# Moving the segment border of a fused attention, delta-rule and expert kernel behind the normed rows

**Profiler page.** How to read it: one execution, slowest core, us unless ns; L and a number is a source line. 1 busy time by engine, 2 the same in 40 slices (tenths; PEclk the granted TensorE clock), 3 DMA queues, 4 the chain that set the end, 5 groups by cost and what they waited for, 6 DMA issues and landing times. The chain is left out here.

```text
span 3747.3 us, 36754 instructions
## 1 busy us (share of the span) xinstructions
PE 2189.7 (58%) x11089; PEld 1220.4 (33%) x11089; DVE 2156.3 (58%) x6671; ACT 360.7 (10%) x649; POOL 2091.2 (56%) x2078
## 2 busy tenths in 40 slices
PE   6899866566567465644664565555663333434455
PEld 4666654433455142413332332323241000100111
DVE  4333687746767785577656775577656554444400
ACT  2322110110110110001000100010000000000000
POOL 1000147456536566666666666566666767776665
PEclk9999977786768677767776676767676555655677
DMA  8514389789859899999999999899989999999998
GB/s 281 153 61 114 103 294 354 249 295 396 309 186 353 304 339 396 366 345 345 382 400 342 338 369 403 337 349 349 399 325 346 379 359 373 365 380 357 368 374 308
DMA packets 418957, 1203.40 MB, mean 321 GB/s; under 512 B 63345, under 2 KB 139970, under 8 KB 416834
## 3 DMA queue, kind: packets, MB, share of 16 engines
q0 software_dynamic: 294912, 1073.87, 76.0%
q1 hardware_dynamic: 41842, 83.00, 6.1%
q10 hardware_dynamic: 82000, 44.08, 4.2%
HBM read 1179.80 MB, written 21.00 MB: 320 GB/s over the span
## 5 line engine op out<-in xcount | busy, mean ns | idle before, releaser
L1023 POOL DMA_INDIRECT U<-in_expert_u,eidx x1024 | 1042.9, 1018 | 570.5 <-issue 286.8
L2131 DVE CUSTOM_DVE_ANT_0 U<-U,h1c 128x512 f32<-128x512 f32 x1368 | 872.9, 690 | 478.1 <-DMA U<-in_expert_u,eidx 344.9
L1032 POOL DMA_INDIRECT V<-in_expert_v,eidxT x704 | 718.0, 1020 | 447.1 <-POOLq L1030 223.3
L1380 PE MATMUL bank<-V,ZH 128*32 128x512 f32 x3200 | 602.8, 838 | 607.6 <-DMA V<-in_expert_v,eidxT 478.7
L1380 PEld LDWEIGHTS bank<-V,ZH 128*32 128x32 f32 x3200 | 120.3, 136 | 979.2 <-issue 974.0
L2120 DVE CUSTOM_DVE_ANT_0 U<-U,h1c 128x1024 f32<-128x1024 f32 x256 | 304.3, 1225 | 80.8 <-DMA U<-in_expert_u,eidx 58.4
L1197 PE MATMUL bank<-arena,wq 128*128 128x128 f32 x1856 | 264.4, 297 | 44.8 <-issue 32.9
L317 PE MATMUL bank<-V,U 128*128 128x387 f32 (+2 forms) x896 | 265.6, 455 | 10.6 <-PEq L315 10.4
L1197 PEld LDWEIGHTS bank<-arena,wq 128*128 128x128 f32 x1856 | 245.1, 210 | 70.1 <-issue 69.2
L1380 PE MATMUL bank<-arena,ZH 128*32 128x512 f32 x512 | 139.9, 980 | 201.4 <-DMA arena<-in_expert_v,eidxT 141.9
L1054 POOL COPY eidx<-eidx_n 128x128 uint32<-128x128 uint32 x8 | 2.9, 366 | 407.4 <-POOLq L1053 407.4
(11 more groups left out here) (305 smaller groups left out, 2911.4 us busy)
## 6 DMA issues: line engine op xcount, KB each, us to landing
arena<-in_w_out SPq DMA_DIRECT2D x56, 512.0 KB
U<-in_w_in ACTq DMA_DIRECT2D x36, 512.0 KB
U<-in_expert_u,eidx POOLq DMA_INDIRECT x1024
V<-in_expert_v,eidxT POOLq DMA_INDIRECT x800
raw<-proj_dram SPq DMA_DIRECT2D x8, 1344.0 KB
wq<-in_w_query SPq DMA_DIRECT2D x4, 2048.0 KB, 17.0
proj_dram<-U ACTq DMA_DIRECT2D x33, 192.0 KB
arena<-in_w_query SPq DMA_DIRECT2D x6, 1024.0 KB
```

The source lines that it names most:

```text
L1023: pool.indirect_dma_start(U[:, c % NU, :], None, expert_u[0], rows(ap=eidx[:, e, c:c + 1], axis=0)).then_inc(g_u[c % NU], 16)
L1032: pool.indirect_dma_start(v_rows[r][:, c % 4, :], None, expert_v[0], rows(ap=eidxT[:, e, token:token + 1], axis=0)).then_inc(g_v[2 * r + c ...
L1380: last = nc.tensor.matmul(acc_ps[NSTEP * j:NSTEP * j + NSTEP, 512 * n:512 * n + 512], Zb[:, at - i:at - i + NSTEP], buf[j][:, 512 * n:512 ...
L2131: ins = nc.vector.tensor_tensor_reduce(out=U[:, c % NU, lo:lo + D // 2], in0=U[:, c % NU, lo:lo + D // 2], in1=rows[:, lo:lo + D // 2], sc ...
```

**Old kernel.**

- median of 3 runs: 3778.0 us (3762.27 to 3780.11)
- the profiled execution: 3749.22 us, span 3747.3 us
- TensorE matmul / weight load busy: 2189.7 us (58%) / 1220.4 us (33%)
- VectorE busy: 2156.3 us (58%)
- ScalarE busy: 360.7 us (10%)
- GpSimd busy (2,048 indirect DMAs, about 1.02 us each): 2091.2 us (56%)
- DMA: 1203.40 MB, mean 321 GB/s; 1073.87 MB of it by the indirect gathers
- mean granted TensorE clock: 0.737

**Reference program.**

```python
q = jnp.einsum('bsd,de->bse', h, w_query).reshape(B, S, PEER_HEADS, 2, PEER_QUERY_DIM // 2)
scores = jnp.einsum('bshpd,hpnd->bshpn', q, sub_keys)
s_top, i_top = lax.top_k(scores, K)                       # K = 16
cand = (s_top[..., 0, :, None] + s_top[..., 1, None, :]).reshape(B, S, PEER_HEADS, K * K)
best, ci = lax.top_k(cand, K)
expert = i1 * N_KEYS + i2
gates = jax.nn.softmax(best, axis=-1)
...
def block(args):                                          # 128 tokens
    xt, et, gt = args
    u = jnp.take(expert_u, et, axis=0)
    act = jax.nn.gelu(jnp.einsum('tkd,td->tk', u, xt), approximate=False) * gt
    return jnp.einsum('tk,tkd->td', act, jnp.take(expert_v, et, axis=0))
```

**Change tried.** The segment border now lies behind piece 22. In the mixed stretch and in the loop a segment does pieces 0 to 22 of the tile two ahead, later in the segment than before; pieces 23 to 36 of that tile open the next segment, ahead of pieces 37 to 49. So segment T-2, which had only pieces 37 to 49 beside it, now has 23 to 49. The arena is in use in it at first, so the V ring of tile T-3 has two rings for its first 12 steps and four after. The turned index list of piece 48 goes to another PSUM bank for tiles 2 and up, since the mixing of the next tile now uses bank 0 beside it. TensorE waits for h1T at the start of a segment.

```diff
--- before.py
+++ after.py
@@ -45,6 +45,7 @@
 
 
 MIXED_RING = [i % 2 for i in range(NSTEP)]
+WIDER_RING = [i % 2 if i < 12 else i % 4 for i in range(NSTEP)]
 LAST_RING = [i % 4 for i in range(NSTEP)]
 NRING = 4
 HEADS_UP = 31
@@ -83,18 +84,15 @@
 LATE_MIX = phase(list(range(9, 23)) + list(range(31, 37)),
                  [1, 2, 4, 5, 7, 8, 9, 10, 12, 12, 13, 14, 15, 17, 25, 26, 27, 28, 29, 30])
 LATE_MIX_PE = tensor_phase(LATE_MIX, **route_phase(18, 2), n35=31)
-NEXT_MIX = phase(list(range(23)) + list(range(31, 37)),
-                 [31, 33, 34, 35, 36, 37, 38, 39, 40, 41, 42, 43, 44, 45, 46, 47, 48, 49, 49, 51, 53, 54, 55,
-                  62, 63, 63, 63, 63, 63])
-NEXT_MIX_PE = tensor_phase(NEXT_MIX, **route_phase(57, 2))
-FIRST_TAIL = phase(range(37, 50), [33, 34, 38, 40, 42, 44, 46, 48, 50, 52, 54, 60, 61])
-FIRST_TAIL_PE = {48: 60, 49: 62}
-MIX = phase(list(range(23)) + list(range(31, 37)),
-            [7, 9, 11, 13, 15, 17, 19, 21, 23, 25, 27, 29, 31, 33, 35, 36, 37, 39, 39, 41, 43, 45, 47,
-             55, 57, 59, 60, 62, 63])
-MIX_PE = tensor_phase(MIX, **route_phase(49, 1))
-TAIL = phase(range(37, 50), [1, 3, 10, 14, 18, 20, 22, 26, 28, 30, 32, 50, 52])
-TAIL_PE = {48: 51, 49: 54}
+NEXT_MIX = phase(range(23), [31, 32, 34, 35, 36, 38, 39, 40, 42, 43, 44, 46, 47, 48, 50, 51, 52, 53, 53, 56, 57, 59, 61])
+NEXT_MIX_PE = tensor_phase(NEXT_MIX)
+FIRST_TAIL = phase(range(37, 50), [33, 34, 38, 40, 41, 43, 45, 46, 48, 49, 50, 51, 55])
+FIRST_TAIL_PE = {48: 54, 49: 56}
+MIX = phase(range(23), [23, 25, 27, 29, 31, 33, 35, 36, 38, 39, 41, 42, 44, 45, 47, 48, 50, 51, 51, 54, 57, 59, 61])
+MIX_PE = tensor_phase(MIX)
+TAIL = phase(range(31, 50), [14, 16, 18, 19, 21, 22, 24, 26, 28, 30, 32, 34, 36, 38, 40, 42, 44, 46, 54])
+TAIL_PE = tensor_phase({}, **route_phase(8, 1), n35=24, n48=53, n49=55)
+TAIL_ACT = {26: TAIL_PE[26], 30: TAIL_PE[30], 39: TAIL[39]}
 SUM_AT, ROWS_AT = 4, 6
 CONVS = range(6, 18)
 NCHUNK = 22
@@ -136,7 +134,9 @@
 
 def ring_of(t, i):
 
-    return LAST_RING[i] if isinstance(t, int) and t >= T - 3 else MIXED_RING[i]
+    if isinstance(t, int) and t >= T - 3:
+        return WIDER_RING[i] if t == T - 3 else LAST_RING[i]
+    return MIXED_RING[i]
 
 
 def units_beside(n):
@@ -752,6 +752,10 @@
         def lists_for(t):
 
             return lists_of[0 if isinstance(t, int) and t == 0 else 1]
+
+        def ids_ps(t):
+
+            return banks[0][:, 2 * P:3 * P] if isinstance(t, int) and t < 2 else g[3][:, 0:P]
 
         def streamed(t):
 
@@ -937,15 +941,16 @@
             if isinstance(t, int) and t == 0:
                 return 32 * (4 * (r < 2) + MIXED_RING[NSTEP // 2:i + 1].count(r))
             if isinstance(t, int) and t >= T - 3:
-                return 32 * (first_fills[r] + (T - 4) * tile_fills[r] + (t - (T - 3)) * LAST_RING.count(r)
-                             + LAST_RING[:i + 1].count(r))
+                past = WIDER_RING.count(r) if t > T - 3 else 0
+                ring = LAST_RING if t > T - 3 else WIDER_RING
+                return 32 * (first_fills[r] + (T - 4) * tile_fills[r] + past + ring[:i + 1].count(r))
             return (t * tile_fills[r] + (first_fills[r] - tile_fills[r] + MIXED_RING[:i + 1].count(r))) * 32
 
         def wide_arrived(t, i, c):
 
             if i % 4 < 2:
                 r = i % 4
-                return 32 * ((first_fills[r] + (T - 4) * tile_fills[r] + 2 * LAST_RING.count(r)) * (t > 0) + i // 4 + 1)
+                return 32 * ((first_fills[r] + (T - 4) * tile_fills[r] + WIDER_RING.count(r) + LAST_RING.count(r)) * (t > 0) + i // 4 + 1)
             return 16 * ((132 if t > 0 else 16) + c // 16) + 16
 
         with nc.Block() as block:
@@ -1086,8 +1091,8 @@
                 with pool.Fori(0, T // 2 - 2):
                     for e in range(2):
                         mixed(e, MIXED_RING)
-                for e in range(2):
-                    mixed(e, LAST_RING)
+                mixed(0, WIDER_RING)
+                mixed(1, LAST_RING)
                 for c in range(P):
                     v_wide(1, c)
 
@@ -1328,7 +1333,7 @@
                             last = nc.tensor.transpose(b0[:, k * P:(k + 1) * P], h1n[:, k * P:(k + 1) * P], ident)
                         last.then_inc(b_h1T_ps, 1)
                     elif 23 <= n <= 30:
-                        if n == 23:
+                        if n == 23 and isinstance(t, int) and t < 3:
                             pe.wait_ge(b_h1T, 1)
                             pe.sem_inc(b_h1T, -1)
                         queries(n - 23, t)
@@ -1342,7 +1347,7 @@
                     elif n == 48:
                         pe.wait_ge(b_fex, 1)
                         pe.sem_inc(b_fex, -1)
-                        nc.tensor.transpose(b0[:, 2 * P:3 * P], flat(lists_for(t).fex), ident).then_inc(b_fexT, 1)
+                        nc.tensor.transpose(ids_ps(t), flat(lists_for(t).fex), ident).then_inc(b_fexT, 1)
                     elif n == 49:
                         pe.wait_ge(b_fexT_read, 1)
                         pe.sem_inc(b_fexT_read, -1)
@@ -1408,6 +1413,9 @@
 
                 def segment(t, ahead):
 
+                    if ahead > 0:
+                        pe.wait_ge(b_h1T, 1)
+                        pe.sem_inc(b_h1T, -1)
                     seed()
                     for s in range(USEG):
                         if s == 4:
@@ -1419,8 +1427,6 @@
                                 at(MIX_PE, half, t + 2)
                         weighted(t - 1, s)
                         if s == 0:
-                            if ahead > 0:
-                                piece(35, t + 1)
                             norm_rows(2, t_ln)
 
                 pe.wait_ge(b_load, 80)
@@ -1643,7 +1649,7 @@
                     for s in range(USEG):
                         for half in (2 * s, 2 * s + 1):
                             if ahead > 0:
-                                at(TAIL, half, t + 1)
+                                at(TAIL_ACT, half, t + 1)
                             if ahead > 1:
                                 at(MIX_PE, half, t + 2)
                         if 4 <= s <= 24 and s % 4 == 0:
@@ -2006,6 +2012,9 @@
                         if n == 33 and not resident:
                             dve.wait_ge(b_scores, 1)
                             dve.sem_inc(b_scores, -1)
+                        if n == 33 and isinstance(t, int) and t == T - 1:
+                            for r in range(2, NRING):
+                                dve.sem_inc(g_vfree[r], 1)
                         half = (n - 31) // 2
                         for hp in range(PH * half, PH * half + PH):
                             nc.vector.max(top[:, hp, 0:8], score(hp)).then_inc(s_dve, 1)
@@ -2109,7 +2118,7 @@
                     elif n == 49:
                         dve.wait_ge(b_fexT, 1)
                         dve.sem_inc(b_fexT, -1)
-                        nc.vector.tensor_copy(eidxT_n[:, :], b0[:, 2 * P:3 * P]).then_inc(s_dve, 1)
+                        nc.vector.tensor_copy(eidxT_n[:, :], ids_ps(t)).then_inc(s_dve, 1)
                         dve.wait_ge(s_dve, 1)
                         dve.sem_inc(s_dve, -1)
                         dve.sem_inc(g_tile, 1)
@@ -2254,8 +2263,6 @@
                     at(NEXT_MIX, half, 3)
                 with dve.Fori(0, T - 4) as t:
                     segment(t + 2, 2)
-                for r in range(2, NRING):
-                    dve.sem_inc(g_vfree[r], 1)
                 segment(T - 2, 1)
                 segment(T - 1, 0)
                 scale_gates()
```

**Forecast.** The steady part was taken as bound by the gathers, with time to win only where their stream breaks. 25 us (mixed stretch) + 12 (loop borders) - 3 (five segments) = 34 us, giving 3744 us, range 3708 to 3782 us.

**Outcome.** Change in run time: +0.93%.

The changed kernel took 3804.63 us (median of 13 runs, 3787.3 to 3822.4), the kernel before 3765.7 us in the 13 runs beside it (3753.75 to 3789.87). The ratio is 1.0093, with a 95% interval of 1.0067 to 1.0119: the change made the kernel 0.9% slower, where I had forecast 0.9% faster.

A forecast was written before the change was run, and what follows sets the result against it.

The forecast's parts named there:

- the gathers bound the steady part: Steady part: GpSimd issues 26 or 27 gathers in 40 us, DMA engines 0.94 to 1.04 busy; time won only at breaks.
- The gain at the mixed stretch, put at 25 us: End of the mixed stretch: without the index wait and late top-k, 25 us won, 22 seen plus spill into neighbouring windows.
- The gain at the loop's borders, put at 12 us: Four loop borders: second index search, 4.5 us, leaves; about 4 us each, some hidden by ring buffers, 12 us.
- the 3 us taken off for what moves in the other direction: Five segments together: queries behind the border, T-2's routing, top-k and fewer V rings cost 3 us; engines idle enough.
- My strongest way to a slower kernel: Behind the border, late queries stall VectorE about 12 us in five segments: 60 us lost, about 3804 us; slower's chance 0.12.
- The low clock: Queries at half steps 8 to 16, 38 us a tile, run just behind the border where the granted clock was 0.59.

**Why the prediction was wrong.**

**The main cause.** The change made the kernel 0.9% slower (ratio 1.0093) because its new table squeezes mixing pieces 6 to 15 of every loop segment to 1.4 half steps apart on average (halves 35 to 48), where they had stood two apart through piece 14. Each of these pieces is an exchange between TensorE, ScalarE and VectorE, and the same TensorE stream holds the weighted steps that free V slots, the same VectorE stream the dots that free U slots. With the pieces close together two of them (6 and 7, and again 10 and 11) follow each other on TensorE with no weighted step between, and the waits of one exchange run into the next; 22.0 to 35.9 us pass from one weighted step to the next over pieces 10 and 11 (14.5 us of the longest is a late answer of ScalarE whose cause is not shown), and GpSimd, which gathers ahead by no more than 8 U rows and 8 V rows, stops. In the four loop segments gathers 161 to 192 took 66.6 us in place of 46.5 us. Two runs show it from both sides. The changed kernel with the mixing pieces put back to the old spacing, and all else as changed, came to a ratio of 1.0014 (0.9976 to 1.0053). The kernel before with nothing but the new spacing came to 1.0122 (1.0091 to 1.0153). That the spacing costs the time is shown so; that the pairs in one half step are what makes it cost is argued from the traces.

**What limits the loop.** I said that the gathers bound the steady part and that time can only be won, and so lost, where their stream breaks. That held. Trainium Architecture — The Big Picture, a page of the Trainium skill, says in its section Inside one NeuronCore that each engine has its own instruction stream and that they synchronize only through semaphores. By that, an engine waiting in a piece does nothing of what stands behind it, and the trace agrees: TensorE's wait of 15.3 us in piece 10, for ScalarE, held back a weighted step, and GpSimd then stood 8.6 us for a V slot.

**The gain at the mixed stretch, put at 25 us, was right.** The mixed stretch is the segment ahead of the loop, where GpSimd had stood 12 us for the next tile's indices. That wait and the top-k behind the last dot are gone; the 48th gather behind this border came 25.3 us earlier, the gates of the next weighted sum were turned 26.8 us earlier in the profile, and GpSimd did 81 instructions from 1160 to 1280 us in place of 65.

**The gain at the loop's borders, put at 12 us, was right in kind and too small.** Over the four loop borders the 64 gathers ahead of a border took 30.8 us less in the profile and the 48 behind it 14.8 us less (381.2 in place of 412.0 us, 275.6 in place of 290.4 us). That is some 46 us. Part of it is work that was only moved to the middle of the segment, so it is not all gain.

**The step that failed is the 3 us taken off for what moves in the other direction.** In the profile the stretches that became slower in each of the four loop segments cost about 30 us together: 20.1 us at gathers 161 to 192, 4.1 us at 49 to 64 beside the queries, 6.1 us at 97 to 160. I wrote that the engines were idle enough for most of it, and I priced the routing and the narrower rings of segment T-2, but not the mixing pieces, which the change also moved and set closer. Idle shares do not answer that question. In the place of the loss TensorE was busy 45 to 52 us of 70 and VectorE 46 to 50 us, and with the old spacing they were just as busy while GpSimd did 181 instructions in place of 145. What had to be read was the table itself: how many halves lie between TensorE's part and VectorE's part of each exchange, and whether a weighted step lies between two pieces. With TensorE's halves rounded up to even ones, pieces 6 and 7 both fell on 36, and 10 and 11 on 42. The spacing is not the whole of the failed step: without the new spacing the kernel was level (1.0014), where I had forecast 0.9% faster.

**My strongest way to a slower kernel was not the way it went.** It gave 3804 us, and the median was 3804.63 us; that is luck. I had TensorE falling behind with the queries at a low clock behind the border, and VectorE waiting some 12 us for scores in each segment. Both waits are there: VectorE waited up to 9.9 us for the second half of the scores (31.0 us in four waits), and GpSimd 6.3 to 9.2 us for a V slot about 85 us into each loop segment. The low clock is there only in part: the granted clock was 0.79 to 0.83 over windows of 40 us at the queries, and 1.00 in the middle of them, which is 2.4 GHz. Rows of the changed kernel at the queries of the second loop segment (length, busy us of PE, PEld, DVE, ACT, POOL, PEclk, DMA, GB/s):

```profile
1673.00:1713.00 40.00, 29.56 (x217) 24.60 (x221) 12.85 (x40) 1.23 (x2) 21.61 (x23) 0.79 0.83 304
1700.00:1720.00 20.00, 18.02 (x152) 14.60 (x145) 5.45 (x19) 1.01 (x1) 10.85 (x12) 1.00 0.96 341
...
1716.96 1.68 DVE L2020 MAX8 wq<-bank 128x8 f32<-128x128 f32 x8 [9.94 <-DVEq L2011]
```

And most of the loss is made up. With the queries cut to one eighth those 16 gathers fell from 30.6 us to 22.8 us, but the kernel still had a ratio of 1.007 (1.0028 to 1.0112).

**A crowded VectorE is not the reason either.** With 79 us of its top-k work left out the changed kernel was no faster (1.0109, interval 1.0023 to 1.0195), and the kernel before with the same omission stayed where it was (0.998).

**What stays open.** Which of the exchanges costs most was not found. Moving pieces 11 to 15 alone helped the 16 gathers beside them (26 us in place of 35 us) but left the 16 ahead at 33 us, and the ratio at 1.0081; the pair 6 and 7 may be the rest, but it was not moved alone. Nor was it found why the kernel with the old spacing is only level: its gathers 97 to 128 took 57.2 us, where two kernels with the old border took 48.6 and 49.3 us. Segment T-2 took 380 us in place of 370 us in the profile, with 26 us of waits for V slots where there were none before; whether the narrower ring or the routing does that was not tried. And in the run that put the old spacing back the two tables differ in all pieces from 0 to 19 but 9 and 10, so the run shows the spacing as a whole, not one pair.

**What to carry to other kernels.**

When background work is cut into pieces between the steps of a stream that must not stop, price a new schedule by the spacing of the exchanges between the engines, not by busy shares. Where a piece waits for another engine, leave a full step of the stream between the two parts, on every engine that also frees the stream's buffers, and keep every gap between two such steps shorter than the buffers last. The first is what these runs suggest; only the spacing as a whole was tested. To see it in a trace, count the issues of the stream in equal windows and compare them place by place; a schedule table put alone into the old kernel is a cheap test of it.

**What the runs showed of the hardware that I had not expected.**

- TensorE at times issues matmuls about 0.7 us or a small multiple of it apart, with nothing that the profile shows to wait for. The timeline of after in the queries of the second loop segment:

```profile
1668.23 1.73 PE L1202 MATMUL bank<-arena,wq 128*128 128x128 f32 x14
...
1672.31 0.27 PE L1202 MATMUL bank<-arena,wq 128*128 128x128 f32 x1 [1.13 <-issue]
1673.71 0.37 PE L1202 MATMUL bank<-arena,wq 128*128 128x128 f32 x1 [1.14 <-issue]
1674.44 0.37 PE L1202 MATMUL bank<-arena,wq 128*128 128x128 f32 x1 [0.35 <-issue]
```

  Fourteen passes take 1.7 us at first; of the next ones, sixteen take 16.9 us (1670.0 to 1686.9 us). Summed over gaps above 0.3 us, the queries lost 13, 13, 11, 7 and 13 us this way in the five segments of after that have them behind the border, in the first four mostly between the 33rd and the 64th of the 256 passes. The kernel before has such gaps too, some 8 us over the queries of each of its last three loop segments. ScalarE gave late answers, which may be the same thing: in the second loop segment it took up a semaphore 14.3 us after TensorE had set it. What causes it was not isolated.
- The same kernel before had medians of 3765.7, 3799.16 and 3801.01 us in the three groups of runs, those beside the result and those on the two chips of the experiments, up to 0.9% apart, as much as the effect under study. Only ratios taken on one chip could be compared.
- The granted clock fell to 0.5 to 0.7 in stretches where TensorE had waited for rows, and stood at 1.00 (2.4 GHz) from 1700 to 1720 us, in the queries behind the border near 1615 us; so only a part of the routing there ran at the low clock that I had feared.
